# Four feed-forwards whose norm factor is multiplied into their results, and five unrolled

### What is the reference?

```python
def rmsnorm(x, g, eps=1e-6):
    return x * lax.rsqrt(jnp.mean(x * x, axis=-1, keepdims=True) + eps) * g

def swiglu_2(h, w_gate, w_up, w_down):            # 1024 -> 2752 -> 1024
    return (jax.nn.silu(h @ w_gate) * (h @ w_up)) @ w_down

x = first_block(x, ...)                            # ends with a modulated feed-forward
for l in range(2):
    x = x + 0.5 * swiglu_2(rmsnorm(x, ffn1_norm[l]), *ffn1[l])
    h = rmsnorm(x, mix_norm[l])
    ...                                            # three mixers give o_a, o_b, o_c
    x = x + jnp.concatenate([o_a, o_b, o_c], axis=-1) @ w_out[l]
    x = x + 0.5 * swiglu_2(rmsnorm(x, ffn2_norm[l]), *ffn2[l])
return rmsnorm(x, final_norm)
```

### Which lines change?

For the four feed-forwards without modulation the products take x times the norm's weight instead of the normed x. The squares are summed after the first gate chunk (`opening`, whose two tiles run side by side). The norm's factor, `rsum_t`, is multiplied on VectorE into each gate sum (`scaled_t`, which Silu then reads) and each up sum (`prod_t`), and the two are multiplied with each other afterwards. Where a result ends ahead of such a feed-forward, its additions to x are done by the feed-forward's own opening, between the splits. The last down chunk of every unrolled feed-forward goes by pairs of output tiles. All five feed-forwards on 256 tokens lose their hardware loop. The mixers' outputs move to the unused half of x's buffer.

```diff
-        def pe_ffn(pe, n, f, side=False):
+        def pe_ffn(pe, n, f, side=False, late=False):
...
+            def opening(w, tiles):
+
+                jobs = [pe.take("A") for _ in tiles]
+                for j in jobs:
+                    pe.wait_ge(freed["A"][j % 4], pe.opens(j))
+                for k in range(KD):
+                    pe.wait_ge(h_made, h_tiles[k])
+                    for q, (col, width) in enumerate(tiles):
+                        ins = products(banks["A"][jobs[q] % 4][0:width, 0:n], w, (slice(0, P), k, slice(col, col + width)),
+                                       [m[:, k, 0:n] for m in (h_hi, h_lo)], k == 0, k == KD - 1, q == 0 and k == 0)
+                        if k == KD - 1:
+                            ins.then_inc(full["A"][jobs[q] % 4], 1)
+                j = pe.take("V")
+                pe.wait_ge(freed["V"][j % 4], pe.opens(j))
+                for k in range(KD):
+                    if k % 2 == 0:
+                        pe.wait_ge(a_pe, pe.next(a_pe))
+                    ins = pe.eng.matmul(banks["V"][j % 4][:, 0:n], ones[128], squares_t[:, k, :], start=k == 0, stop=k == KD - 1)
+                ins.then_inc(full["V"][j % 4], 1)
+
+            def run(cols, first, end):
...
+                        order = [(q, t) for q in range(len(tiles)) for t in range(KD)]
+                        last = i == len(chunks) - 1
+                        if end and last:
+                            order = [(q, t) for pair in range(0, KD, 2) for q in range(len(tiles)) for t in (pair, pair + 1)]
...
+                    if first and i == 0 and late:
+                        opening(w, tiles)
+                        continue
...
+            if n == T:
+                for turn in range(SEG_TURNS):
+                    run(SEG, turn == 0, False)
+            else:
+                with pe.repeat(SEG_TURNS, per_segment(side), {v_pe: 4}):
+                    run(SEG, True, False)
+            run(f - SEG_TURNS * SEG, False, True)
...
+        def act_ffn(act, n, f, side=False, gain=None):
             act.stage()
-
-            def run(cols, end):
+            if gain:
+                act_hi(act, 0, 0)
+                for k in range(0, KD, 2):
+                    act.wait_ge(x_made, act.next(x_made))
+                    for kk_ in (k, k + 1):
+                        act.eng.activation(h_hi[:, kk_, 0:T], xT[:, kk_, 0:T], ACT.Copy, scale=par(gain, kk_)).then_inc(a_v, 1)
+                    act.eng.activation(squares_t[:, k:k + 2, :], xT[:, k:k + 2, 0:T], ACT.Square).then_inc(a_pe, 1)
+
+            def run(cols, first, end):
...
+                    if gain and first and i == 0:
+                        act_root(act, act.take("V"), rsum_t[:, :], D, par("eps"))
+                    if kind == "gate" and gain:
+                        for _, w in tiles:
+                            j = act.take("A")
+                            act.wait_ge(gate_scaled, act.next(gate_scaled))
+                            act.eng.activation(silb[0:w, j % 4, 0:T], scaled_t[0:w, j % 4, :], ACT.Silu).then_inc(gate_made, 1)
+                    elif kind == "gate":
...
+        def vec_ffn(v, n, f, m, side=False, gain=None, held=None, hold=False):
             v.stage()
-
-            def run(cols, end):
+            if gain:
+                v.seen[hi_made] = v.job["split"]
+                vec_lo(v, 0, 0)
+                for pair in range(KD // 2 + 1):
+                    if pair < KD // 2:
+                        add_pair(v, held[0], pair, n, held[1])
+                        v.eng.sem_inc(x_made, 1)
+                    for k in (2 * pair - 2, 2 * pair - 1) if pair else ():
+                        v.wait_ge(a_v, v.next(a_v))
+                        v.eng.scalar_tensor_tensor(h_lo[:, k, 0:T], xT[:, k, 0:T], par(gain, k), h_hi[:, k, 0:T].bitcast(F32),
+                                                   ALU.mult, ALU.subtract).then_inc(h_made, 1)
+
+            def run(cols, first, end):
...
+                    if gain and first and i == 0:
+                        j = v.take("V")
+                        v.wait_ge(freed["V"][j % 4], v.frees(j))
+                        v.eng.reciprocal(rsum_t[:, :], rsum_t[:, :]).then_inc(v_self, 1)
+                        v.wait_ge(v_self, v.next(v_self))
                     if kind == "gate":
                         gates = [v.take("A") for _ in tiles]
+                        for j, (_, w) in zip(gates, tiles) if gain else ():
+                            v.wait_ge(full["A"][j % 4], v.fills(j))
+                            v.eng.tensor_tensor(scaled_t[0:w, j % 4, :], banks["A"][j % 4][0:w, 0:T], rsum_t[0:w, :],
+                                                ALU.mult).then_inc(freed["A"][j % 4], 1)
+                            v.wait_ge(freed["A"][j % 4], v.frees(j))
+                            v.eng.sem_inc(gate_scaled, 1)
                     if kind != "up":
                         continue
-                    for q, (_, w) in enumerate(tiles):
+                    for q, (_, w) in enumerate(tiles) if gain else ():
+                        jv = v.take("V")
+                        v.wait_ge(full["V"][jv % 4], v.fills(jv, "V"))
+                        v.eng.tensor_tensor(prod_t[0:w, q, :], banks["V"][jv % 4][0:w, 0:T], rsum_t[0:w, :],
+                                            ALU.mult).then_inc(freed["V"][jv % 4], 1)
+                        v.wait_ge(freed["V"][jv % 4], v.frees(jv, "V"))
+                    for q, (_, w) in enumerate(tiles) if gain else ():
+                        v.wait_ge(gate_made, v.next(gate_made))
+                        v.eng.tensor_tensor(hid32[0:w, q, 0:T], silb[0:w, gates[q] % 4, 0:T], prod_t[0:w, q, :],
+                                            ALU.mult).then_inc(v_self, 1)
+                        v.wait_ge(v_self, v.next(v_self))
+                        v.eng.sem_inc(v_a, 1)
+                    for q, (_, w) in enumerate(tiles) if not gain else ():
...
+                jobs = [("A", v.take("A")) for _ in range(4)] + [("V", v.take("V")) for _ in range(4)]
+                if not (end and hold):
+                    add_to_x(v, jobs, n, m, end)
+                return jobs, m
...
+            for pair in range(KD // 2):
+                add_pair(v, jobs, pair, n, m)
+                if last:
+                    v.eng.sem_inc(x_made, 1)
+
+        def add_pair(v, jobs, pair, n, m):
+
+            for c in (2 * pair, 2 * pair + 1):
+                p, j = jobs[c]
                 v.wait_ge(full[p][j % 4], v.fills(j, p))
...
-            ffn(T, F1, 7, None, 8)
-            eng.wait_ge(s_tab2, 16)
+            vec_norm(v, T, 7, None, split=FFN)
+            held = vec_ffn(v, T, F1, 8, hold=True)
             for l in range(2):
-                ffn(T, F2, None, f"n1_{l}", None)
+                vec_ffn(v, T, F2, None, gain=f"n1_{l}", held=held)
+                if l == 0:
+                    eng.wait_ge(s_tab2, 16)
                 vec_norm(v, T, None, f"nm_{l}")
-                vec_mix2(v, l)
-                ffn(T, F2, None, f"n2_{l}", None)
+                held = vec_mix2(v, l)
+                held = vec_ffn(v, T, F2, None, gain=f"n2_{l}", held=held, hold=l == 0)
             vec_norm(v, T, None, "final")
```

More of the change, by code:

```diff
@@ L243, in build @@
         split_used, hi_made = sem("split_used"), sem("leading_part_made")
+        gate_scaled, gate_made = sem("gate_tile_scaled"), sem("gate_tile_activated")
         plan = {"writer": None}
@@ L276, in build @@
         rsum, _ = room(22528, TC)
+        squares_t, scaled_t, prod_t = squares[:, :, T:TC], silb[:, :, T:TC], hid32[:, :, T:TC]
+        rsum_t, _ = room(23552, T)
         assert _end <= 24064
@@ L548, in products @@
                 return ins
-            def run(cols):
+            def opening(w, tiles):
[17 more added lines that the diff above has]
+            def run(cols, first, end):
                 hidden_at = 0
@@ L574, in run @@
                         w = [m[:, b, :].rearrange("p (r c) -> p r c", r=2) for m in (w_hi, w_lo)]
[L575 to L584, removed]
+                        order = [(q, t) for q in range(len(tiles)) for t in range(KD)]
+                        last = i == len(chunks) - 1
+                        if end and last:
+                            order = [(q, t) for pair in range(0, KD, 2) for q in range(len(tiles)) for t in (pair, pair + 1)]
+                        for q, t in order:
+                            p, j = jobs[t]
+                            r = slice(0, tiles[q][1])
+                            done = last and q == len(tiles) - 1
+                            ins = products(banks[p][j % 4][:, 0:n], w, (r, q, slice(t * P, t * P + P)),
+                                           [m[r, hidden_at + q, 0:n] for m in (hid_hi, hid_lo)],
+                                           hidden_at + q == 0, done, q == 0 and t == 0)
+                            if done:
+                                ins.then_inc(full[p][j % 4], 1)
```

(75 more changed lines are left out.)

### Where does the old version spend its time?

One profiled execution on the slowest core, in us unless ns is written; L12 is line 12 of the kernel. 1 busy time (PEld: TensorE's weight loads), 2 busy tenths in 40 slices (PEclk: granted clock), 3 DMA queues, 4 the chain that ended last, 5 costly groups with the idle time before them and its releaser, 6 DMA issues.

```text
span 3543.8 us, 50889 instructions
## 1 busy us (share of the span) xinstructions
PE 3260.5 (92%) x20636; PEld 2702.1 (76%) x20636; DVE 1632.1 (46%) x2216; ACT 1229.9 (35%) x1826; POOL 62.4 (2%) x27
## 2 busy tenths in 40 slices
PE   6999989988999999999999999999589999995898
PEld 4777757554888778886647999978479999784798
DVE  2222348763333333333464555525645555256454
ACT  4222233553222242222254444412234444122343
POOL 0000012000000000000000000001000000010000
PEclk8999989999999999999999999999699999997999
DMA  6544311562222222222204444522035454220353
GB/s 276 194 155 155 131 60 60 206 234 83 95 95 95 83 83 95 95 95 96 102 5 155 179 155 177 179 107 73 1 131 179 154 180 178 106 73 1 121 186 109
DMA packets 60691, 437.44 MB, mean 123 GB/s; under 512 B 6752, under 2 KB 8032, under 8 KB 8160
## 3 DMA queue, kind: packets, MB, share of 16 engines
q1 hardware_dynamic: 59216, 424.70, 32.8%
q0 software_dynamic: 576, 7.26, 0.5%
q10 hardware_dynamic: 720, 2.91, 0.2%
HBM read 433.78 MB, written 1.05 MB: 123 GB/s over the span
## 4 chain that ended last, share of the span: by engine, by line
PE 82%; DVE 10%; ACT 4%; DMA 2%; issue 2%; DVEq 0%; SPq 0%; ACTq 0%
PE bankA L541 28%; PE bankV L541 27%; PE bankA L474 12%; PE bankV L474 4%; PE bankA L380 2%; DMA ring<-in_stream 2%; DVE arena L813 2%; PE bankA L952 1%; PE bankV L915 1%; ACT arena L328 1%; PE bankV L1611 1%; DVE arena L433 1%; PE bankA L941 1%; ACT h_hi L335 1%; DVE arena L817 1%
## 5 line engine op out<-in xcount | busy, mean ns | idle before, releaser
L411 DVE TENSOR_TENSOR w_lo<-ring,w_hi 128x2048 fp32r<-128x2048 f32 x264 | 605.1, 2292 | 906.3 <-ACT w_hi L405 900.2
L405 ACT ACTIVATE w_hi<-ring 128x2048 fp32r<-128x2048 f32 x264 | 503.9, 1909 | 541.5 <-PE bankA L541 413.7
L541 PE MATMUL bankA<-h_hi,w_lo 128*128 128x256 f32 (+2 forms) x1408 | 472.1, 335 | 59.1 <-DVE h_lo L453 54.3
L541 PE MATMUL bankA<-h_lo,w_hi 128*128 128x256 f32 (+2 forms) x1408 | 462.5, 329 | 0.0
L541 PE MATMUL bankA<-h_hi,w_hi 128*128 128x256 f32 (+2 forms) x1408 | 462.2, 328 | 0.0
L541 PE MATMUL bankV<-h_hi,w_lo 128*128 128x256 f32 (+2 forms) x1408 | 456.0, 324 | 2.1 <-DVE w_lo L411 2.0
L541 PE MATMUL bankV<-h_lo,w_hi 128*128 128x256 f32 (+2 forms) x1408 | 454.3, 323 | 0.0
L541 PE MATMUL bankV<-h_hi,w_hi 128*128 128x256 f32 (+2 forms) x1408 | 454.2, 323 | 0.0
L474 PE MATMUL bankA<-hT,ring 128*128 128x256 f32 (+2 forms) x1296 | 335.4, 421 | 27.3 <-DVEq L2073 13.9
L541 PEld LDWEIGHTS bankA<-h_hi,w_lo 128*128 128x128 f32 (+1 forms) x1408 | 272.4, 193 | 104.8 <-issue 56.5
L474 PEld LDWEIGHTS bankA<-hT,ring 128*128 128x128 f32 (+1 forms) x1296 | 251.1, 195 | 108.9 <-issue 55.0
(11 more groups left out here) (265 smaller groups left out, 4560.8 us busy)
## 6 DMA issues: line engine op xcount, KB each, us to landing
ring<-in_stream SPq DMA_DIRECT2D x404, 1024.0 KB, 4.8
shared<-in_tab POOLq DMA_DIRECT2D x1, 2144.0 KB, 12.9
xT<-in_xT ACTq DMA_DIRECT2D x1, 2048.0 KB, 17.7
arena<-in_bias POOLq DMA_DIRECT2D x1, 2048.0 KB, 9.2
pk<-in_pack POOLq DMA_DIRECT2D x1, 1613.0 KB, 11.0
shared<-in_tab POOLq DMA_DIRECT2D x1, 1280.0 KB, 14.3
out<-hT SPq DMA_DIRECT2D x1, 1024.0 KB, 4.5
const<-in_const ACTq DMA_DIRECT2D x1, 513.0 KB, 6.3
```

What stands on the lines that cost most here:

```text
L405: act.eng.activation(w_hi[:, sp % 2, :], ring[:, c % WEIGHT_SLOTS, :], ACT.Copy).then_inc(hi_made, 1)
L411: v.eng.tensor_tensor(w_lo[:, sp % 2, :], ring[:, c % WEIGHT_SLOTS, :], w_hi[:, sp % 2, :].bitcast(F32), ALU.subtract).then_inc(used[c % W ...
L541: ins = pe.eng.matmul(out, l[wc], r, start=start and q == 0, stop=stop and q == 2)
```

### What were the times without the change?

| | before |
|---|---|
| time, median of three | 3543.44 us |
| profiled execution, time / span | 3545.57 us / 3543.8 us |
| TensorE busy | 3260.5 us (92%) |
| VectorE busy | 1632.1 us (46%) |
| ScalarE busy | 1229.9 us (35%) |
| chain that ended last | TensorE 82%, VectorE 10%, ScalarE 4% |
| mean granted TensorE clock | 0.956 of full speed |

### Did it help?

Change in run time: +0.16%.

The changed kernel took 3549.93 us in the median against 3543.6 us before it; the ratio is 1.0016 with a 95% interval of 1.001 to 1.0023. The profiled executions spanned 3551.4 us after and 3543.8 us before.

The account below looks back on a forecast made before the run. TensorE was taken to set the pace in the feed-forwards, waiting only at norms. 20 us gained at the starts (first pairs' cost deducted), minus 18 in the steady state, plus 1.5 from reordering: some 4 us faster, 3539 us, range 3518 to 3560.

Parts of the forecast that it names:

- The starts of the feed-forwards: At four boundaries ahead of the feed-forwards: 9.3 us off each, less about 2.5 us of waiting at two of them.
- an opening without waits: At a boundary, first gate chunk directly behind the work ahead, then the sums of squares: 5.76 + 3.73 = 9.5 us.
- The first two pairs: Root, reciprocal, two multiplications and Silu ahead of the third chunk's split give back 3 us in each feed-forward.
- The steady state: Up chunks after the first pair: two more VectorE operations exceed 0.59 us slack, losing 0.65 us at each of 28, 18 us.
- The fear in the prediction: Strongest case against: inserted operations use up a pair's slack, losing 1.1 us per pair, 31 us, ending at 3553; slower 0.27.
- The order of the last down chunk: Reordered last down chunks gain about 0.5 us at each of three norms, 1.5 us in the sum.
- The missing loop: Hardware loop removed from the feed-forwards: the prediction put nothing on it.

### Why the time rose, and where the prediction failed

The prediction, made from the trace before, was 3539 us (3518 to 3560), 4 us faster than before. Measured was 3549.93 us against 3543.6, slower by 0.16% (interval 0.1 to 0.23%).

**The steps that failed.** The sum was 32 us gained at the starts of the four feed-forwards, 12 given back in their first two pairs of chunks, 18 in the chunks behind, and 1.5 gained by the new order of the last down chunks. The last term had the wrong sign: the order costs 4.4 us in these chunks, for a change of row count that the forecast did not have. Two more were sized too low: the first two pairs gave back 16.4 us and the chunks behind them 23.1. Together these three are about 15 us worse than forecast, the starts 4 us better, and the forecast gain was only 4 us.

**The main cause.** The norm's factor was multiplied into the up sums on the one chain with almost no slack: up sum, hidden tile, its leading part on ScalarE, then w_hi and w_lo, the leading part and the rest of the next weight chunk. ScalarE takes up w_hi only after the leading parts, so every operation of VectorE behind the up sum delays the weights. Before, w_lo was ready 0.59 us early; with two more operations the up chunks start 12.29 us apart instead of 11.52. With the same factor put on the gate's Silu result, the same number of VectorE operations, the kernel took 3524.46 us, 0.54% faster than the kernel before; with the extra product alone put into the kernel before, it took 3570.15 us against 3546.72. So moving the two operations of each up chunk is worth about 25 us, of which the traces show 23.3 us in the four feed-forwards, and that decides the sign of the outcome.

**The starts of the feed-forwards: right in direction, 4 us too low.** Forecast were 9.3 us off each of four boundaries, less 2.5 us at two of them: 32 us. From the end of the work ahead to the first up chunk it was 18.6 to 19.2 us before and 8.85 to 11.63 after: 36.2 us gained. The two behind a mixer took 8.85 us, below the 9.5 that were forecast for an opening without waits. At the one behind an unmodulated feed-forward, additions and splits did pace the opening, but it ended 9.85 us after the last product, 0.3 us above the 9.5; at the one behind the modulated feed-forward, whose additions last 0.5 us each and which starts 1.57 us late, 2.1 us were lost. So the forecast that both of these wait 2.5 us failed too, to the other side. It also read 2110.49 us as the end of the last down product, where the sums of squares begin; the product ended at 2110.11, so 0.4 us of this boundary were left out.

**The first two pairs: mis-sized.** About 3 us each were forecast for the root, the reciprocal, the two multiplications and the Silu ahead of the third chunk's split. It was 4.1 us, 16.4 in all. The third chunk started 2.5 us later, TensorE waiting 2.3 us for w_lo, and the up chunk behind it started 7.33 us after it instead of 5.76 (the 7.49 of the chain reach to the end of the last product), which the forecast had not got. Of this 1.57 us, 0.1 is the wait itself (a chunk that waited takes 5.86), and the rest is the clock. The changed kernel over that chunk (us; busy us and count of each engine; granted clock; DMA share; GB/s):

```profile
2127.80:2135.40 7.60, 7.52 (x50) 7.52 (x51) 5.11 (x9) 3.05 (x4) 0.00 (x0) 0.78 0.38 138
```

The mean granted clock was 0.78. The first products behind those 2.3 us of idle time start 0.12 us apart, those from 2129.4 to 2132.8 us 0.21 apart, and the rest 0.12 again: part of the chunk ran at 1.2 GHz and part at 2.4. All four openings of the changed kernel show this. The kernel before paid such a price too, in its first gate chunk (0.63 between 2119.0 and 2129.3 us, 10.23 us for 48 products); it was moved, and made smaller, not removed. It does not always fall there: with the factor on the gate and the old order together, one of the four third chunks had the full clock behind a wait as long, and the next chunk started 5.86 us after it; there the opening ahead had a clock of 0.84 and took 0.75 us longer than in the changed kernel. The Trainium skill, "TensorE: Matmul & The Clock Gate", section "What's actually happening", has the clock throttled by default and released by activity; the trace agrees in that the lower level stands in both of these chunks behind a wait of TensorE.

**The steady state: right in its mechanism, 5 us too low.** Forecast was 0.65 us for each of 28 up chunks, 18 us. Each started 0.68 us later and the gate chunk behind it 0.1 us later: an up chunk that waited takes 5.86 us from its start to the next chunk's, one that follows at once 5.76. With the ends of the segments it was 23.1 us. The fear in the prediction, 1.1 us per pair, did not come: it was 23.1 / 28 = 0.8.

**The order of the last down chunk: the sign was wrong.** It was to give 0.5 us at three norms. The feed-forwards have 2752 hidden columns, so this chunk has a tile of 128 rows and one of 64, and by pairs TensorE changes between them seven times instead of once. From first to last start, the last 48 products take 6.93 us, and 5.82 in the changed kernel with this order undone: 4.4 us over four feed-forwards. At the three norms the order gives 0.16 us each, not 0.5, and at the one opening behind such a chunk 1.1 us, so its net cost is 2.8 us. The total of the kernel without it (ratio 1.0013, interval 1.0004 to 1.0023) does not differ measurably from the changed kernel's, so this cost is shown in the trace alone.

**The missing loop: nearly right.** It was put at nothing. The feed-forward ahead of the four, only unrolled, keeps its 5.76 us per chunk on both sides and has 23.1 us for four down chunks in both. But its first up chunk starts 10.5 us after its first gate chunk instead of 11.5. With the loop, a load of activation tables stood on ScalarE ahead of w_hi, and TensorE waited 1.0 us for w_lo (start, us, what, in the kernel before):

```profile
1916.43 1.28 ACT L405
...
1919.67 2.30 DVE w_lo L411
```

Without the loop there is no such load at this place, and the program has 50 of them instead of 65. The kernel before with the extra product alone keeps its loops, and has the 11.5 us and the 65 loads. So this was worth about 1 us, once; it is part of the 2.2 us gained ahead of the four.

Measured 36 us gained, and 16, 23 and 4 us given back: minus 36 plus 44 is about 8 us lost. The forecast had 32 gained, 12 and 18 given back, and 1.5 us from the order. Each term was off by 4 to 6 us, and three of the four in the same direction; in a sum of large terms that almost cancel, this was enough to change the sign. That the forecast of 3539 us lies only 11 us from the measured time is luck in part: misses of 15 us one way and 4 us the other stand behind it. The mixers, in which the instructions of TensorE are the same but for the moved outputs, differ by +5.0 and -2.8 us between the two profiles; the last section says why.

### What carries over to other kernels?

When a factor is moved behind a product, ask for every place it could be multiplied in, not only whether it commutes: of two factors that meet in one product, put it on the one that is ready first, here the gate, so that nothing is added behind the operand that arrives last. The slack of a chain (0.59 us here) is read from two rows, when the operand was ready and when it was used, and an added operation is priced against that slack, times the turns. A reordering that mixes tiles of different row counts pays at each switch; keep tiles of one shape together.

### What did the runs show of the hardware?

A change of the stationary operand between 128 and 64 rows cost 0.19 us at the switch, where starts are otherwise 0.12 us apart. The loads themselves last as long for 64 rows as for 128 (0.18 and 0.19 us), as the Trainium skill says in "TensorE: Matmul & The Clock Gate", section "LDWEIGHTS (loading the stationary operand)": the time goes by the columns, not by the rows. The trace agrees with that for the load itself; what is lost is its start. Otherwise a load starts with the product before its own; at the switch (start, us; the loads of the changed kernel) there are 0.32 us between two of them, and the second starts no sooner than its own product, at 2315.29:

```profile
2314.97 0.19 PEld L544 LDWEIGHTS bankV<-hid_hi,w_hi 128*128 128x128 f32 x1
2315.29 0.18 PEld L544 LDWEIGHTS bankV<-hid_hi,w_lo 64*128 64x128 f32 x1
```

The granted clock makes some microseconds of difference between executions of nearly equal instructions. A stretch of 15 us among the first products of the first mixer, which start at 2323.97 us before and at 2324.76 after (us; busy us and count of TensorE, its weight loads, VectorE, ScalarE and GpSimd; granted clock; DMA share; GB/s), first in the kernel before:

```profile
2335.00:2350.00 15.00, 15.00 (x78) 13.40 (x78) 0.00 (x0) 1.34 (x5) 0.00 (x0) 1.00 0.38 141
```

and in the kernel after, 2 us later on its clock:

```profile
2337.00:2352.00 15.00, 15.00 (x62) 13.11 (x63) 0.00 (x0) 1.05 (x4) 0.00 (x0) 0.77 0.28 91
```

The same stage got 1.00 of the clock in one and 0.77 in the other, and 78 products against 62. Over the first 100 products of TensorE from the norm's sums on, the kernel after falls 4.7 us behind, which is nearly all of the 5.0 us at this mixer. At the second mixer the roles were turned (0.77 before, 0.89 after). One profile of each kernel so can't carry a verdict on some 5 us. The medians of 17 executions can: 6.3 us between them here, within a spread of 9 us in the changed kernel and 14.5 us in the one before.
